# A norm's root moved behind the matmuls of a feed forward, and every fourth weight remainder moved to GpSimd

## The edit

The gain alone is now applied in the merge's residual: `late_hi` and `late_lo` split the gained, unscaled activations of the merge's tile pair j into `m_hi` and `m_lo` while the merge goes on. The sums of squares are folded on GpSimd and summed by two matmuls between the two tiles of the feed forward's third unit (`late_sums`). VectorE multiplies each unit's products in PSUM by the root before ScalarE takes the first tap. From the second turn on, GpSimd makes the remainder that is issued in the first step of a turn, in four pieces; the units of the first turn are apart from the loop.

```diff
-    ph_ffn2 = Phase(plan, 2 * DFF // UC, 4)
+    ph_ffn2 = Phase(plan, 2 * DFF // UC, 4, first=1)
...
+    def pool_makes_lo(i, k):
+        return k == 0 and not (isinstance(i, int) and i == 0)
+
+    def split_lo_turn(ph, i, k):
+
+        turn, t, n = split_unit(ph, i, k)
+        nc.gpsimd.wait_ge(hi_done, turn * ph.body + (t + 1))
+        nc.gpsimd.wait_ge(lo_done, turn * ph.body + t)
+        for at in range(0, n, n // 4):
+            cols = slice(at, at + n // 4)
+            a = nc.gpsimd.tensor_tensor(w_lo[t % RING][:, cols], raw[t % RAW][:, cols], w_hi[t % RING][:, cols].bitcast(F32),
+                                        ALU.subtract)
+        a.then_inc(lo_done, 1)
...
-    LATE = {"ffn0": ("ffn", 0), "mix1": ("mix", KT), "ffn1": ("ffn", KT)}
+    LATE = {"ffn0": ("ffn", 0), "mix1": ("mix", KT), "ffn1": ("ffn", KT), "ffn2": ("ffn2", 0)}
...
     def late_sums(name):
 
+        n = late_width(name)
         nc.tensor.wait_ge(sem("sq_folded"), folded[name] + 3)
         for t in range(2):
-            mm = nc.tensor.matmul(ps[:, 7, 0:T1], ones, work[:, t, 0:T1], start=t == 0, stop=t == 1)
+            mm = nc.tensor.matmul(ps[:, 7, 0:n], ones, work[:, t, 0:n], start=t == 0, stop=t == 1)
         mm.then_inc(sem("ss_done"), 1)
...
         fold_squares("ffn2", NF)
+        for i, k in ph_ffn2.steps(pool):
+            if pool_makes_lo(i, k):
+                split_lo_turn(ph_ffn2, i, k)
         fold_squares("final2", T1)
...
-        residual_act(ph_merge, CF)
-        norm_finish_act("ffn2", KT, CF, D, (u_h(NF),))
-
-        act.preload_act_table_set("silu_and_others")
+        split_hi(ph_merge, 0, 0)
+        split_hi(ph_merge, 0, 1)
+        merged_hi(0)
+        split_hi(ph_merge, 0, 2)
+        merged_hi(1)
+        merged_squares(0)
+        split_hi(ph_merge, 0, 3)
+        merged_hi(2)
+        merged_squares(1)
+        merged_hi(3)
+        merged_squares(2)
+        merged_squares(3)
...
         for i, k in ph_ffn2.steps(act):
-            split_hi(ph_ffn2, i, k)
+            opening = isinstance(i, int) and i == 0
+            if not (opening and k in (1, 2)):
+                split_hi(ph_ffn2, i, k)
+            if opening and k == 0:
+                split_hi(ph_ffn2, i, 1)
+                split_hi(ph_ffn2, i, 2)
+                late_roots("ffn2")
+                act.preload_act_table_set("silu_and_others")
             if k == 2:
                 f2_hi(i * 2, 0)
             j, s, p = i * 2 + k // 2, (k // 2) % 2, ph_ffn2.pair(k)
-            act.wait_ge(unit_done, ph_ffn2.unit(i, k) + 1)
+            act.wait_ge(sem("f2_scaled"), ph_ffn2.unit(i, k) - ph_ffn2.u0 + 1)
...
-        square_sums("ffn2", NF)
         ffn_pe(ph_ffn2, NF, "ffn2")
...
-        residual_dve(ph_merge, CF)
-        norm_dve("ffn2", h_at(CF), ("ffn2", 0), KT, NF, (u_h(NF), u_l(NF)))
...
+        split_lo(ph_merge, 0, 0)
+        split_lo(ph_merge, 0, 1)
+        merged_added(0)
+        split_lo(ph_merge, 0, 2)
+        merged_lo(0)
+        merged_added(1)
+        merged_lo(1)
+        split_lo(ph_merge, 0, 3)
+        merged_added(2)
+        merged_lo(2)
+        merged_added(3)
+        merged_lo(3)
 
         for i, k in ph_ffn2.steps(dve):
-            split_lo(ph_ffn2, i, k)
+            opening = isinstance(i, int) and i == 0
+            if opening and k == 0:
+                for n in range(3):
+                    split_lo(ph_ffn2, i, n)
+                dve.wait_ge(sem("rstd_done"), norm_at["ffn2"][0] + 1)
+            j, s, p = i * 2 + k // 2, (k // 2) % 2, ph_ffn2.pair(k)
+            cv = cva if k % 2 == 0 else cvb
+            dve.wait_ge(unit_done, ph_ffn2.unit(i, k) + 1)
+            nc.vector.tensor_tensor(pair_ap(p, NF), pair_ap(p, NF), rstd[:, 0:NF].unsqueeze(1).to_broadcast([P, 2, NF]), ALU.mult)\
+                .then_inc(sem("f2_scaled"), 1)
+            if not opening and k != 0 or k == 3:
+                split_lo(ph_ffn2, i, k, behind_pool=k == 1)
             if k == 2:
                 ffn_lo("ffn2", i * 2, 0)
-            j, s, p = i * 2 + k // 2, (k // 2) % 2, ph_ffn2.pair(k)
-            cv = cva if k % 2 == 0 else cvb
             dve.wait_ge(sem("f2_tap0"), ph_ffn2.unit(i, k) - ph_ffn2.u0 + 1)
```

More of the change, by code:

```diff
@@ L378, in split_hi, with split_lo @@
         nc.scalar.activation(w_hi[t % RING][:, 0:n], raw[t % RAW][:, 0:n], ACT.Copy).then_inc(hi_done, 1)
-    def split_lo(ph, i, k):
+    def split_lo(ph, i, k, behind_pool=False):
         if (u := split_unit(ph, i, k)) is None:
@@ L386, in split_lo @@
         nc.vector.wait_ge(hi_done, turn * ph.body + (t + 1))
+        if behind_pool:
+            nc.vector.wait_ge(lo_done, turn * ph.body + t)
         if t == POOL_LO.stop:
@@ L427, in build @@
         norm_n[0] += 1
-        norm_n[1] += 0 if name in ("mix0", "ffn0", "mix1", "ffn1") else nk
+        norm_n[1] += 0 if name in ("mix0", "ffn0", "mix1", "ffn1", "ffn2") else nk
         norm_n[2] += nsq
@@ L492, in square_sums, with late_width @@
         mm.then_inc(sem("ss_done"), 1)
+    def late_width(name):
+        return NF if name == "ffn2" else T1
     def late_sums(name):
+        n = late_width(name)
         nc.tensor.wait_ge(sem("sq_folded"), folded[name] + 3)
         for t in range(2):
-            mm = nc.tensor.matmul(ps[:, 7, 0:T1], ones, work[:, t, 0:T1], start=t == 0, stop=t == 1)
+            mm = nc.tensor.matmul(ps[:, 7, 0:n], ones, work[:, t, 0:n], start=t == 0, stop=t == 1)
         mm.then_inc(sem("ss_done"), 1)
     def late_roots(name):
-        one = norm_at[name][0]
+        one, n = norm_at[name][0], late_width(name)
         nc.scalar.wait_ge(sem("ss_done"), one + 1)
-        nc.scalar.activation(log_ms[:, 0:T1], ps[:, 7, 0:T1], ACT.Ln, scale=1.0 / D, bias=eps[:, 0:1]).then_inc(sem("ln_done"), 1)
+        nc.scalar.activation(log_ms[:, 0:n], ps[:, 7, 0:n], ACT.Ln, scale=1.0 / D, bias=eps[:, 0:1]).then_inc(sem("ln_done"), 1)
         nc.scalar.wait_ge(sem("ln_done"), one + 1)
-        nc.scalar.activation(rstd[:, 0:T1], log_ms[:, 0:T1], ACT.Exp, scale=-0.5).then_inc(sem("rstd_done"), 1)
+        nc.scalar.activation(rstd[:, 0:n], log_ms[:, 0:n], ACT.Exp, scale=-0.5).then_inc(sem("rstd_done"), 1)
     xh_total, xl_total = [0], [0]
@@ L860, in residual_dve, with late_half, late_source @@
                                                 None, ALU.mult).then_inc(sem("out_gained"), 1)
+    def late_half(name, u, m, j, t):
+        return paired(m)[:, j, t, 0:NF] if name == "ffn2" else paired(u)[:, j, t, 0:T1]
+    def late_source(name, j, t):
+        return paired(h)[:, j, t, CF if name == "ffn2" else C1]
     def late_hi(name, j, t):
@@ L865, in late_hi @@
         gain = gains[:, bass.ds(j * 2 + (g0 + t), 1)]
-        nc.scalar.activation(paired(u_hi)[:, j, t, 0:T1], paired(h)[:, j, t, C1], ACT.Copy, scale=gain)\
+        nc.scalar.activation(late_half(name, u_hi, m_hi, j, t), late_source(name, j, t), ACT.Copy, scale=gain)\
             .then_inc(sem("xh_done"), 1)
@@ L873, in late_lo @@
         nc.vector.wait_ge(sem("xh_done"), j * 2 + (split_at[name] + t + 1))
-        nc.vector.scalar_tensor_tensor(out=paired(u_lo)[:, j, t, 0:T1], in0=paired(h)[:, j, t, C1], scalar=gain,
-                                       in1=paired(u_hi)[:, j, t, 0:T1].bitcast(F32), op0=ALU.mult, op1=ALU.subtract)\
+        nc.vector.scalar_tensor_tensor(out=late_half(name, u_lo, m_lo, j, t), in0=late_source(name, j, t), scalar=gain,
+                                       in1=late_half(name, u_hi, m_hi, j, t).bitcast(F32), op0=ALU.mult, op1=ALU.subtract)\
             .then_inc(sem("xl_done"), 1)
@@ L996, in ffn_pe @@
                       (lambda: late_sums(name)) if late and k == 2 else None,
-                      k == (3 if name in LATE else 1) or late and k == 1)
+                      k == 1 if name == "ffn2" else k == 3 or late and k == 1)
     def down_pe(name, ph):
@@ L1719, in _, with merged_hi, merged_squares @@
         merge_hi(3)
-        residual_act(ph_merge, CF)
-        norm_finish_act("ffn2", KT, CF, D, (u_h(NF),))
-        act.preload_act_table_set("silu_and_others")
+        def merged_hi(j):
+            for t in range(2):
+                if t:
+                    act.wait_ge(pair_read[ph_merge.pair(j)], ph_merge.used_before(0, j) + 1)
+                else:
+                    act.wait_ge(sem("half_added"), 16 + j + 1)
+                late_hi("ffn2", j, t)
+        def merged_squares(j):
+            for t in range(2):
+                nc.scalar.activation(paired(work)[:, j, t, 0:NF], paired(h)[:, j, t, CF], ACT.Square).then_inc(sem("sq_done"), 1)
+        split_hi(ph_merge, 0, 0)
[10 more added lines that the diff above has]
+        merged_squares(3)
         def f2_hi(j, s):
@@ L2866, in _, with merged_added, merged_lo @@
         dve.wait_ge(sem("h_normed"), KT)
-        residual_dve(ph_merge, CF)
-        norm_dve("ffn2", h_at(CF), ("ffn2", 0), KT, NF, (u_h(NF), u_l(NF)))
-        for i, k in ph_ffn2.steps(dve):
-            split_lo(ph_ffn2, i, k)
```

(16 more changed lines are left out.)

## The program it belongs to

```python
        stream = stream + (g_a * y_a + g_b * y_b) @ w_merge_out[l]

        h = rms_norm_2(stream, ffn_norm_g[l])
        up = causal_depthwise_conv(h @ ffn_up[l], ffn_dw_w[l], ffn_dw_b[l])
        a, b_ = jnp.split(up, 2, axis=-1)
        stream = stream + (jax.nn.silu(a) * b_) @ ffn_down[l]
```

## The kernel as it stood

| what | value |
|---|---|
| median of 3 runs | 1094.17 us (1093.02 to 1094.59) |
| profiled execution: its own time, its span | 1094.0 us, 1092.2 us |
| PE busy | 1067.7 us (98%) |
| DVE busy | 755.4 us (69%) |
| ACT busy | 576.5 us (53%) |
| POOL busy | 222.4 us (20%) |
| chain that ended last | PE 90%, DVE 4%, ACT 3% |

### Its profile

The page is one execution under the profiler, slowest core; times in us unless marked ns, Lnnn a source line. Parts: engine busy times, 40 slices in busy tenths (PEclk is TensorE's granted clock), DMA queues, the critical chain, the costliest instruction groups (busy, mean ns, idle before and its releaser), DMA issues.

```text
span 1092.2 us, 22246 instructions
## 1 busy us (share of the span) xinstructions
PE 1067.7 (98%) x8774; PEld 1045.0 (96%) x8774; DVE 755.4 (69%) x1233; ACT 576.5 (53%) x851; POOL 222.4 (20%) x206
## 2 busy tenths in 40 slices
PE   7999999999999999999999999999999999999997
PEld 7998999999999999999999899999899989999997
DVE  6678565655757766755556588988977667887652
ACT  5668564444545554644445454446767355555542
POOL 1432030000222110300000287785350000000000
PEclk9999999999999999999999999999999999999999
DMA  8744366656675342666555745453344535554551
GB/s 273 210 112 156 94 192 194 195 172 210 215 236 189 121 151 81 192 192 193 173 171 188 217 141 169 149 161 116 117 131 157 177 116 189 192 179 145 165 170 39
DMA packets 187940, 181.31 MB, mean 166 GB/s; under 512 B 17951, under 2 KB 186284, under 8 KB 187867
## 3 DMA queue, kind: packets, MB, share of 16 engines
q1 hardware_dynamic: 187323, 178.20, 51.8%
q0 software_dynamic: 544, 2.10, 0.7%
HBM read 179.24 MB, written 1.05 MB: 165 GB/s over the span
## 4 chain that ended last, share of the span: by engine, by line
PE 90%; DVE 4%; ACT 3%; issue 1%; POOL 0%; DMA 0%; SPq 0%; DVEq 0%; ACTq 0%
PE ps L562 27%; PE ps L563 27%; PE ps L567 26%; DVE w_lo L394 1%; ACT w_hi L378 1%; PE ps L2195 1%; PE ps L2005 1%; PE ps L2127 1%; PE ps L2012 1%; PE ps L557 1%; PE ps L2202 1%; PE ps L1846 1%; POOL w_lo L406 0%; PE ps L2024 0%; PE ps L2025 0%
## 5 line engine op out<-in xcount | busy, mean ns | idle before, releaser
L394 DVE TENSOR_TENSOR w_lo<-raw,w_hi 128x2048 fp32r<-128x2048 f32 (+3 forms) x157 | 333.6, 2138 | 135.1 <-ACT w_hi L378 134.7
L378 ACT ACTIVATE w_hi<-raw 128x2048 fp32r<-128x2048 f32 (+3 forms) x182 | 316.2, 1753 | 32.6 <-PE ps L567 22.4
L562 PE MATMUL ps<-u_hi,w_hi 128*128 128x256 f32 x944 | 265.5, 281 | 2.5 <-DVE w_lo L2370 2.2
L563 PE MATMUL ps<-u_lo,w_hi 128*128 128x256 f32 x944 | 262.5, 278 | 0.0
L567 PE MATMUL ps<-u_hi,w_lo 128*128 128x256 f32 x932 | 259.1, 278 | 0.0
L562 PE MATMUL ps<-m_hi,w_hi 128*128 128x258 f32 (+2 forms) x792 | 230.4, 291 | 4.3 <-DVE m_lo L524 2.5
L563 PE MATMUL ps<-m_lo,w_hi 128*128 128x258 f32 (+2 forms) x792 | 225.4, 285 | 0.0
L567 PE MATMUL ps<-m_hi,w_lo 128*128 128x258 f32 (+2 forms) x786 | 223.7, 285 | 0.0
L562 PEld LDWEIGHTS ps<-u_hi,w_hi 128*128 128x128 f32 x944 | 178.8, 189 | 3.4 <-DVE w_lo L2370 2.6
L563 PEld LDWEIGHTS ps<-u_lo,w_hi 128*128 128x128 f32 x944 | 178.6, 189 | 0.2
L567 PEld LDWEIGHTS ps<-u_hi,w_lo 128*128 128x128 f32 x932 | 176.4, 189 | 0.0
(11 more groups left out here) (374 smaller groups left out, 1680.7 us busy)
## 6 DMA issues: line engine op xcount, KB each, us to landing
raw<-in_w_in SPq DMA_DIRECT2D x24, 1024.0 KB, 5.4
raw<-in_w_gate SPq DMA_DIRECT2D x22, 1024.0 KB, 5.4
raw<-in_w_up SPq DMA_DIRECT2D x22, 1024.0 KB, 5.4
raw<-in_ffn_up SPq DMA_DIRECT2D x22, 1024.0 KB, 5.1
raw<-in_w_down SPq DMA_DIRECT2D x16, 768.0 KB, 4.5
raw<-in_od_w_qkv SPq DMA_DIRECT2D x12, 1024.0 KB, 5.2
raw<-in_w_down SPq DMA_DIRECT2D x16, 640.0 KB, 4.3
raw<-in_ev_w_in SPq DMA_DIRECT2D x7, 1024.0 KB, 10.6
```

The costliest lines, as they stand in the source:

```text
L378: nc.scalar.activation(w_hi[t % RING][:, 0:n], raw[t % RAW][:, 0:n], ACT.Copy).then_inc(hi_done, 1)
L394: nc.vector.tensor_tensor(w_lo[t % RING][:, 0:n], raw[t % RAW][:, 0:n], w_hi[t % RING][:, 0:n].bitcast(F32), ALU.subtract).then_inc(lo_don ...
L562: nc.tensor.matmul(out_ap, a_h, b_h, start=start and n == 0, stop=False)
L563: nc.tensor.matmul(out_ap, a_h, b_l, start=False, stop=False)
```

## Forecast, written ahead of the run

TensorE was taken to bound this stretch. Three turns at 1.8 us and 6.6 for the opening make 12 us of waits; clock falls add 3.5, less 5.4 gained at the norm: some 10 us slower, 1103.5 us, between 1091 and 1110.

## Measured

Slower: a run takes 0.9% more time than it did.

The changed kernel takes 1103.03 us (median of 4 runs, 1102.8 to 1103.89), the kernel before, beside it, 1093.6 us. The ratio is 1.009, with a 95% interval of 1.0078 to 1.0102. The profiled execution took 1103.89 us, with a span of 1101.9 us.

A forecast was written before the change was run, and what follows sets the result against it.

The forecast's parts named there:

- The chain of a turn: Last feed forward, each turn: root 0.6 us, remainder 2.29, taps to rounding 3.5, GpSimd 5.03; remainder about 1.8 us late.
- The opening: Start of the last feed forward: root after two and a half units, four units queued on VectorE, waits 2 and 4.6 us.
- The seam: At the norm before the last feed forward: products start at once, sums of about 1.1 us remain, about 5.4 us gained.
- The clock: Behind TensorE's waits in the last feed forward: falls cost 1.7 us after the long one, half a microsecond after others, 3.5 together.
- The sum: Over the whole kernel: 12 us of waits plus 3.5 of clock falls, less 5.4 gained, some 10 us slower.

## Review

### Why the prediction was right

The forecast was 1103.5 us, by waits of TensorE for the weight remainders (`w_lo`, the weights less their rounded part) that GpSimd makes. It came to 1103.03.

**The main cause.** In the changed kernel TensorE waits for GpSimd's weight remainder in every turn after the first; a turn is four weight units, some 5.8 us of TensorE each. VectorE multiplies a unit's products by the root and makes a weight remainder before it can finish that unit's taps and gate; ScalarE rounds the next weights only behind the gate; and GpSimd then takes 4.99 us. That chain is 13.4 us from the unit's end, and TensorE asks after 11.6. The waits for GpSimd, five in all, are 9.1 us of idle time, and the clock that falls behind the longest costs 1.7. With GpSimd's remainders moved to the third step of a turn, where the weights are rounded 7.2 us before TensorE asks instead of 3.4, the kernel took 1093.24 us, and with all of them on VectorE 1093.38: the 9.4 us over the kernel before are gone, with the root still behind the matmuls. GpSimd's remainders without the late norm took 1094.53 us. Each half of the change alone costs 0.1% or nothing; together they cost 0.9%.

**The chain of a turn** was the forecast's main step: the root (0.6 us), a remainder (2.29), 3.5 us of taps, gate and rounding, the weights, and GpSimd's 5.03 us, ending 1.8 us late. The mechanism was right, and the three waits are 1.8 us each from product to product. The forecast's own steps end at 975.24 where TensorE asks at 973.63, 1.6 us late, and it wrote 1.8; the trace has it so, with 0.70 us for the root and short gaps between the steps. The Trainium skill (GPSIMD Engine Reference, Elementwise — side-by-side cycle accounting) gives GpSimd 1.96 times VectorE's time for an addition of two inputs of 2048 float32 elements; this case's traces show 4.99 us, in four pieces, against 2.28 for a subtraction of that size, 2.2 times.

**The opening** was estimated, without a working, as waits of 2 and 4.6 us behind a root that comes after two and a half units. They were 1.4 and 4.1 us from product to product: about half a microsecond too much for each, in the right order. With VectorE in GpSimd's place for the second one's remainder the kernel took 1097.7 us, and that wait fell from 3.92 to 1.13 us of idle time. With all remainders on VectorE both are left, 1.24 and 1.09 us, while the later turns have none: so much is the queue that the late root leaves on VectorE, and the rest of the second wait is GpSimd's slower work behind that queue.

**The seam**, the stretch between merge and feed forward where the norm stood, was to give back 5.4 us: 4.8 of sums and waiting and 1.7 of slow clock, less 1.1 for the sums that remain. The sums took 0.7 us. But one wait was missed: the feed forward's first unit and the merge's last use the same pair of PSUM banks, so the first product waited, 1.0 us from product to product, until VectorE had added the merge's last pair. Counted by products, below, the seam gave 4.4 us, so this term was 1.0 us too high.

**The clock** was to fall behind every wait, 1.7 us after the long one and half a microsecond after the others. It fell behind the long one alone, which cost 1.7 us. With idle times up to 1.7 us the rows show 1.00. A long fall and four short ones would make 3.7 us, where the forecast wrote 3.5; 1.7 was measured.

**The sum** can be checked by the start of the same product in both traces. The rows show the merge's last product and the 240th product of the feed forward, which ends its fifth unit, in the kernel before and then in the changed one:

```profile
885.20 0.28 PE L567 MATMUL ps<-o_hi,w_lo 128*128 128x258 f32 x1
920.67 0.28 PE L567 MATMUL ps<-m_hi,w_lo 128*128 128x258 f32 x1
...
885.41 0.28 PE L587 MATMUL ps<-o_hi,w_lo 128*128 128x258 f32 x1
916.51 0.28 PE L587 MATMUL ps<-m_hi,w_lo 128*128 128x258 f32 x1
```

The way takes 35.47 us before and 31.10 after: 4.4 us gained. From there to the end of the span the changed kernel loses 13.9 us: 5.5 in the opening's two waits, 5.5 in three turns, 1.7 by the clock, 1.0 in the down projection (waits of 0.4 and 0.9, less 0.35 that the kernel before has there), and some 0.2 that these terms leave over. That is 9.5 us in all; the medians differ by 9.4. So the forecast's sum, 10.1 us, had the waits of the opening 1.1 too high, the loss by the clock 1.8 and the gain at the seam 1.0, and it left out 1.0 in the down projection. These errors mostly cancelled. The 1103.5 itself lies 9.3 us above the 1094.17 that it started from, less than its own sum. The path and the main term were right; that the total came within half a microsecond is luck.

**Why the late norm alone gains nothing** follows from the run with all remainders on VectorE, 1093.38 us. The seam's 4.4 us are there, and the clock is up. But VectorE has to wait for the root until 903.46, its queue of four units makes TensorE wait 1.24 and 1.09 us, and a wait of 1.40 us comes in the down projection's opening. From product to product that is 1.4 + 1.25 + 1.56 = 4.2 us, nearly all that the seam gave. The third wait is not the queue's. The rows show the last remainder that VectorE makes before the last unit's gate, and ScalarE's rounding behind that gate, in the kernel before and then in this one:

```profile
1017.96 1.75 DVE L394 TENSOR_TENSOR w_lo<-raw,w_hi 128x1536 fp32r<-128x1536 f32 x1
1025.70 5.19 ACT L378 ACTIVATE w_hi<-raw 128x1280 fp32r<-128x1280 f32 x4
...
1019.59 1.75 DVE L396 TENSOR_TENSOR w_lo<-raw,w_hi 128x1536 fp32r<-128x1536 f32 x1
1025.79 5.18 ACT L378 ACTIVATE w_hi<-raw 128x1280 fp32r<-128x1280 f32 x4
```

That remainder now stands behind the last unit's root. So the weights are rounded no sooner, although TensorE comes 1.1 us sooner, and it waits. It is the turn's longer chain once more, at the end; no run varied this step alone.

### What to carry to other kernels

Before work moves to a slower engine, walk the chain from the event that starts it to the moment the product is asked for, with every operation that the same change puts in front. Here a chain of 12.0 us against the 11.6 at hand cost 0.3 us a turn and one of 13.4 cost 1.8, although VectorE, ScalarE and GpSimd were busy for 69, 52 and 22% of the span. Choose the piece of work with the most time before its use, not the one that is due first. And a norm moved off the path defers its root: here the queue that built up until the root came cost 2.6 us of the 4.4 that the move had gained, and the root and the remainder ahead of the last unit's gate most of the rest.

### What the runs showed of the hardware

With GpSimd's remainders moved to the third step of a turn, its four pieces of one took 5.93 to 5.95 us; at the first step, in the changed kernel, a remainder of the same size took 4.97 to 5.00 us. VectorE's gate (`acts`), which reads two operands from SBUF, was slowed as well when it met them. From the groups by line of the kernel with GpSimd at the third step (count, busy us, mean ns, idle before), then two rows of its timelines:

```profile
L2976 DVE TENSOR_TENSOR acts<-acts,work 128x512 f32<-128x512 f32 x11 | 10.3, 935 | 1.3
...
952.53 5.95 POOL L422 TENSOR_TENSOR w_lo<-raw,w_hi 128x512 fp32r<-128x512 f32 x4 [16.44 <-ACT w_hi L378]
...
952.98 1.38 DVE L2976 TENSOR_TENSOR acts<-acts,work 128x512 f32<-128x512 f32 x1
```

The gate that starts during GpSimd's work takes 1.38 us. Each of the four remainders meets one gate, and these four took 1.30 to 1.38 us, the seven others 0.69. In the changed kernel with all remainders on VectorE the same operation takes 693 ns on average. The kernel took 1093.24 us all the same, since TensorE waits for neither there beyond 0.2 us. The Trainium skill (GPSIMD Engine Reference, Specifications) says that GpSimd's SBUF interfaces are shared with VectorE and are contended when VectorE's instruction has two SBUF inputs; these rows agree, though no run here varied the inputs alone.

The other surprise was the granted clock: 3.92 us of idle time were followed by 0.57 over 4 us, nearly the lower level of 1.2 GHz, and idle times of 1.1 to 1.7 us by 1.00. In the kernel before, the norm's stop, eight matmuls for the sums in 2.27 us and then 2.55 us of idle time, was followed by 0.86 over 12 us.
